# Two-layer trunk with a PEER expert mixer: the slot lookups of a pick go from GpSimd to VectorE, its second top-16 takes 112 candidates, and its dots are spread anew

### What is the reference?

```python
q = (xb @ w_q).reshape(PEER_CHUNK, PEER_HEADS, D_KEY)
s1 = jnp.einsum('thc,hkc->thk', q[..., :D_HALF], keys1)   # 128 keys
s2 = jnp.einsum('thc,hkc->thk', q[..., D_HALF:], keys2)   # 128 keys
v1, i1 = lax.top_k(s1, PEER_TOPK)                         # 16 of 128
v2, i2 = lax.top_k(s2, PEER_TOPK)
cand = (v1[..., :, None] + v2[..., None, :]).reshape(..., 256)
cand_idx = (i1[..., :, None] * N_KEYS + i2[..., None, :]).reshape(..., 256)
sc, j = lax.top_k(cand, PEER_TOPK)                        # 16 of 256 pairs
idx = jnp.take_along_axis(cand_idx, j, axis=-1)
g = jax.nn.softmax(sc, axis=-1)
act = jax.nn.gelu(jnp.einsum('thkd,td->thk', u[idx], xb))
out = jnp.einsum('thk,thkd->td', g * act, v[idx])
```

### Which lines change?

The pick is done by VectorE from end to end and `find_slots` on GpSimd is gone. The second top-16 looks at 4x16 + 12x4 = 112 pairs in place of 256. Every stage of a pick takes up to two dots in place of up to four, 20 a pick in place of 14; 15 lone dots follow in place of 5, and 33 in place of 55 stand in the scatter stage, so that none is left behind it (12 before). The weights of tile 1 are worked out in the middle of tile 2's first pick, those of tile 2 after ten of the lone dots.

```diff
+FULL_A, PART_B = 4, 4
+NCAND = FULL_A * TK + (TK - FULL_A) * PART_B
-DOTS_A_PICK = 14
-EXP_AFTER = [12, 40, 78]
-SL_AFTER = [56, 82]
+DOTS_A_PICK = 20
+EXP_AFTER = [12, 42, 76]
+SL_AFTER = [60, 82]
-LONE_DOTS = 5
+LONE_DOTS = 15
+DOTS_TO_WEIGH = 10
 def dots_at(b):
-    return 2 if (b - SCATTER_FROM) % 4 == 1 else 1
+    return 0 if (b - SCATTER_FROM) % 4 == 3 else 1
...
 # GpSimd: find_slots and its calls are gone; gathers stand alone
+            while sent[0] < SLOTS:
+                one_more()
+            for n in range(SLOTS, 2 * SLOTS):
                 gather(layer, n)
...
 # VectorE, pick()
-            steps.add(v.tensor_tensor(cand, V16[0:nr, 0:8:2, :].unsqueeze(3).to_broadcast([nr, 4, TK, TK]), ...
+            steps.add(v.tensor_tensor(full, V16[0:nr, 0:8:2, 0:FULL_A].unsqueeze(3).to_broadcast([nr, 4, FULL_A, TK]), ...
+            steps.add(v.tensor_tensor(part, V16[0:nr, 0:8:2, FULL_A:TK].unsqueeze(3).to_broadcast([nr, 4, TK - FULL_A, PART_B]), ...
...
-            steps.add(v.tensor_scalar(JB[0:nr, :], J[0:nr, :], 15, None, ALU.bitwise_and))
+            steps.add(v.tensor_scalar(JB[0:nr, :], J[0:nr, :], 2, None, ALU.logical_shift_right))
-            steps.add(v.tensor_copy(JAF[0:nr, :], JA[0:nr, :]))
-            steps.add(v.tensor_copy(JBF[0:nr, :], JB[0:nr, :]))
-            if n:
-                v.wait_ge(slots_found, n)
+            steps.add(v.scalar_tensor_tensor(out=JAF[0:nr, :], ...                 # four small operations
+            steps.add(v.tensor_scalar(JSF[0:nr, :], JAF[0:nr, :], ...
+            steps.add(v.scalar_tensor_tensor(out=JSF[0:nr, :], ...
+            steps.add(v.tensor_tensor(JBF[0:nr, :], J[0:nr, :], JSF[0:nr, :], ALU.subtract))
             ...                                                                    # the two 1024-wide hit masks, as before
+            for half in range(2):
+                steps.add(v.tensor_tensor(eq4, eq4, I16F[0:nr, n % 2, half:8:2, :]..., ALU.mult))
+            for half in range(2):
+                ins = v.tensor_reduce(out=SLN[0:nr, i, half, hh * 64:hh * 64 + 64], in_=EQ[0:nr, half, :, :], axis=AXX, op=ALU.add)
...
 # VectorE, picks()
+                    if p == 2 and left[0] == DOTS_A_PICK // 2:
+                        weigh(layer, 1)
-                    for _ in range(min(4, left[0])):
+                    for _ in range(2):
                         dot(layer, sent[0])
...
-                if p % 2 == 0:
-                    weigh(layer, p // 2)
-            weigh(layer, NT - 1)
+                if p == 0:
+                    weigh(layer, 0)
...
-            for _ in range(LONE_DOTS):
+            for n in range(LONE_DOTS):
+                if n == DOTS_TO_WEIGH:
+                    weigh(layer, NT - 1)
                 dot(layer, sent)
```

More of the change, by code:

```diff
@@ L61 @@
 GROUPS_TO = [0, GROUPS[0]]
-DOTS_A_PICK = 14
-EXP_AFTER = [12, 40, 78]
-SL_AFTER = [56, 82]
+DOTS_A_PICK = 20
+FIND_STEPS = 10
+EXP_AFTER = [12, 42, 76]
+SL_AFTER = [60, 82]
 SCATTER_FROM = 84
 HOTS = 4
-LONE_DOTS = 5
+LONE_DOTS = 15
+DOTS_TO_WEIGH = 10
 NORM_LOAD = 160
@@ L305, in trunk @@
     assert c[0] <= RING0
-    CAND = place("cand", [TT, 4, TK * TK], cell=[LNG_AT])
+    CAND = place("cand", [TT, 4, NCAND], cell=[LNG_AT])
     c = [Z0]
@@ L313, in trunk @@
     GS = place("g_sum", [TT, PH], cell=c)
+    JSF = place("pair_row_start", [TT, 64], cell=c)
     HOT0 = c[0]
@@ L623, in _ @@
                                  in_offset=bass.IndirectOffsetOnAxis(ap=PIDX[:, n:n + 1], axis=0)).then_inc(logf_loaded, 16)
[L625 to L641, removed]
         def gather(layer, n):
@@ L651, in experts @@
         def experts(layer):
-            find_slots(layer, 0, 0)
             g.wait_ge(idx_ready, 2 * layer + 1)
@@ L656, in experts, with one_more @@
                 gather(layer, n)
[L657 to L669, removed]
+            sent = [GRING]
+            def one_more():
+                if sent[0] == SLOTS // 2:
+                    g.wait_ge(idx_ready, 2 * layer + 2)
+                gather(layer, sent[0])
+                sent[0] += 1
+            while sent[0] < SLOTS:
+                one_more()
+            for n in range(SLOTS, 2 * SLOTS):
                 gather(layer, n)
@@ L1428, in pick @@
             top16(lambda r: SCR[i][0:nr, rows0 + r, :], lambda r, e: V16[0:nr, r, 8 * e:8 * e + 8], lambda r, e: I16[0:nr, r, 8 * e:8 * e + 8], 8)
-            cand = CAND[0:nr, :, :].rearrange("p h (a b) -> p h a b", a=TK)
+            full = CAND[0:nr, :, 0:FULL_A * TK].rearrange("p h (a b) -> p h a b", b=TK)
+            part = CAND[0:nr, :, FULL_A * TK:NCAND].rearrange("p h (a b) -> p h a b", b=PART_B)
             steps.wait()
[L1431 to L1434, removed]
+            steps.add(v.tensor_tensor(full, V16[0:nr, 0:8:2, 0:FULL_A].unsqueeze(3).to_broadcast([nr, 4, FULL_A, TK]),
+                                      V16[0:nr, 1:8:2, :].unsqueeze(2).to_broadcast([nr, 4, FULL_A, TK]), ALU.add))
+            steps.add(v.tensor_tensor(part, V16[0:nr, 0:8:2, FULL_A:TK].unsqueeze(3).to_broadcast([nr, 4, TK - FULL_A, PART_B]),
+                                      V16[0:nr, 1:8:2, 0:PART_B].unsqueeze(2).to_broadcast([nr, 4, TK - FULL_A, PART_B]), ALU.add))
             steps.add(v.tensor_copy(I16F[0:nr, n % 2, :, :], I16[0:nr, :, :]))
@@ L1449, in pick @@
             steps.wait()
-            steps.add(v.tensor_copy(JAF[0:nr, :], JA[0:nr, :]))
-            steps.add(v.tensor_copy(JBF[0:nr, :], JB[0:nr, :]))
-            if n:
-                v.wait_ge(slots_found, n)
+            steps.add(v.scalar_tensor_tensor(out=JAF[0:nr, :], in0=JB[0:nr, :], scalar=float(FULL_A * (TK - PART_B) // PART_B), in1=JA[0:nr, :],
+                                             op0=ALU.subtract, op1=ALU.max))
+            steps.wait()
+            steps.add(v.tensor_scalar(JSF[0:nr, :], JAF[0:nr, :], float(PART_B), float(FULL_A * (TK - PART_B)), ALU.mult, ALU.add))
+            steps.wait()
+            steps.add(v.scalar_tensor_tensor(out=JSF[0:nr, :], in0=JAF[0:nr, :], scalar=float(TK), in1=JSF[0:nr, :], op0=ALU.mult, op1=ALU.min))
+            steps.wait()
+            steps.add(v.tensor_tensor(JBF[0:nr, :], J[0:nr, :], JSF[0:nr, :], ALU.subtract))
             steps.wait()
@@ L1457, in pick @@
             v.tensor_tensor(EQ[0:nr, 1, :, :], JBF[0:nr, :].unsqueeze(2).to_broadcast([nr, 64, TK]), iota, ALU.is_equal).then_inc(pairs_ready, 1)
+            v.wait_ge(pairs_ready, n + 1)
+            steps.wait()
+            for half in range(2):
+                eq4 = EQ[0:nr, half, :, :].rearrange("p (h k) a -> p h k a", h=4)
+                steps.add(v.tensor_tensor(eq4, eq4, I16F[0:nr, n % 2, half:8:2, :].unsqueeze(2).to_broadcast([nr, 4, TK, TK]), ALU.mult))
+            steps.wait()
+            for half in range(2):
+                ins = v.tensor_reduce(out=SLN[0:nr, i, half, hh * 64:hh * 64 + 64], in_=EQ[0:nr, half, :, :], axis=AXX, op=ALU.add)
+                if half == 0:
+                    steps.add(ins)
+                else:
+                    ins.then_inc(slots_found, 1)
         def weigh(layer, i):
```

### What does the profiler show before the change?

One profiled execution on the slowest core, in us unless ns is written; L12 is line 12 of the kernel. 1 busy time (PEld: TensorE's weight loads), 2 busy tenths in 40 slices (PEclk: granted clock), 3 DMA queues, 4 the chain that ended last, 5 costly groups with the idle time before them and its releaser, 6 DMA issues. The chain is left out here.

```text
span 2276.7 us, 31004 instructions
## 1 busy us (share of the span) xinstructions
PE 2143.9 (94%) x11999; PEld 1912.5 (84%) x11999; DVE 1297.8 (57%) x2887; ACT 519.0 (23%) x1509; POOL 751.9 (33%) x710
## 2 busy tenths in 40 slices
PE   7899999799999999998989999999869999999993
PEld 5559999799999999994545555999869999999993
DVE  1636477759885555543123233747776997554557
ACT  1401111139960000000112120121105993000000
POOL 2001555444343333420021000154554544333332
PEclk9999999899999999998989999999979999999997
DMA  6140788678889999984342115078867999999995
GB/s 213 75 169 1 271 318 324 258 290 309 296 323 410 409 409 409 408 317 148 130 169 83 56 75 203 1 271 334 333 226 291 348 330 363 409 409 409 409 409 196
DMA packets 180387, 615.06 MB, mean 270 GB/s; under 512 B 19860, under 2 KB 21908, under 8 KB 179984
## 3 DMA queue, kind: packets, MB, share of 16 engines
q1 hardware_dynamic: 101392, 327.75, 38.1%
q0 software_dynamic: 78848, 285.31, 33.2%
HBM read 608.77 MB, written 4.22 MB: 269 GB/s over the span
## 5 line engine op out<-in xcount | busy, mean ns | idle before, releaser
L835 PE MATMUL bank<-x_transposed,expert_rows 128*128 128x208 f32 (+1 forms) x4096 | 711.4, 334 | 0.0
L864 PE MATMUL bank<-act,expert_rows 128*128 128x208 f32 (+1 forms) x4096 | 693.6, 333 | 3.2 <-DVE act L1540 2.9
L864 PEld LDWEIGHTS bank<-act,expert_rows 128*128 128x128 f32 x4096 | 692.8, 190 | 3.8 <-DVE act L1540 3.2
L835 PEld LDWEIGHTS bank<-x_transposed,expert_rows 128*128 128x128 f32 x4096 | 692.8, 191 | 0.3 <-issue 0.2
L1492 DVE SCALAR_TENSOR_TENSOR x_nat<-gathered_rows,gather_w,x_nat 128x1024 f32<-128x1024 f32 x256 | 328.7, 1284 | 294.9 <-DMA gathered_rows<-peer_v,gather_idx 293.9
L1484 DVE CUSTOM_DVE_ANT_0 gathered_rows<-gathered_rows,x_nat 128x1024 f32<-128x1024 f32 x256 | 329.8, 1304 | 178.1 <-DMA gathered_rows<-peer_u,gather_idx 177.8
L648 POOL DMA_INDIRECT gathered_rows<-peer_u,gather_idx x256 | 292.1, 1141 | 388.8 <-DVE u_dot_x L1484 296.1
L648 POOL DMA_INDIRECT gathered_rows<-peer_v,gather_idx x256 | 244.5, 955 | 387.4 <-DVE x_nat L1492 363.5
L633 POOL TENSOR_TENSOR hit<-hit,top_idx_f 128x1024 f32<-128x1024 f32 (+2 forms) x24 | 58.4, 2434 | 448.4 <-DVE hit L1457 448.4
L1109 ACT ACTIVATE hot_b<-hot_b,slots_t 128x128 f32<-128x128 f32 x400 | 164.9, 482 | 3.3
L1020 ACT ACTIVATE ln_std<-ln_mean_var 128x1 f32<-128x1 f32 (+2 forms) x12 | 2.4, 204 | 706.5 <-DVE ln_mean_var L1280 706.5
(11 more groups left out here) (245 smaller groups left out, 1560.5 us busy)
## 6 DMA issues: line engine op xcount, KB each, us to landing
expert_rows<-peer_u_t SPq DMA_DIRECT2D x256, 512.0 KB, 6.1
expert_rows<-peer_v SPq DMA_DIRECT2D x256, 512.0 KB, 8.1
peer_w_q<-peer_w_q SPq DMA_DIRECT2D x8, 2048.0 KB, 18.0
fox_w_in<-fox_w_in SPq DMA_DIRECT2D x6, 2048.0 KB, 8.0
rg_w_in<-rg_w_in SPq DMA_DIRECT2D x4, 2048.0 KB, 17.5
rg_w_out<-rg_w_out SPq DMA_DIRECT2D x1, 4096.0 KB, 12.8
gathered_rows<-peer_u,gather_idx POOLq DMA_INDIRECT x256, 7.6
gathered_rows<-peer_v,gather_idx POOLq DMA_INDIRECT x256, 11.2
```

The costliest lines, as they stand in the source:

```text
L835: last = pe.matmul(ps(name, 128, 0, TDS[layer]), lhsT=EXP[slot][:, c * 128:c * 128 + 128], rhs=XT[:, c, N0:N0 + TDS[layer]], start=c == 0, ...
L864: last = pe.matmul(ps(name, 128, 0, TDS[layer]), lhsT=EXP[slot][:, c * 128:c * 128 + 128], rhs=ACTS[:, b, 0:TDS[layer]], start=b == 0, sto ...
```

### How long did it take before?

| what | value |
|---|---|
| device time, median of three | 2279.53 us |
| the profiled execution: its time, its span | 2278.47 us, 2276.7 us |
| mean granted TensorE clock | 0.97 |
| busy: PE, DVE, ACT, POOL | 2143.9, 1297.8, 519.0, 751.9 us |
| u part of layer 1 begins; scatter done | 1494.48 us; 1901 us |
| v part of layer 1 on TensorE begins; ends | 1903.93 us; 1987.68 + 249.87 us |
| tile 0's last add and layer norm of layer 1 done, on DVE | 2256.9 us |
| DVE adding gathered rows (L1492), 256 of them | 328.7 us busy, 294.9 us idle before them |
| GpSimd slot products (L633) and sums (L636) | 58.4 and 92.7 us busy |

### Faster or slower?

The edit saved 0.99% of the run time.

| | before | changed |
|---|---|---|
| median of four runs, one chip | 2280.22 us (2276.52 to 2281.5) | 2257.29 us (2253.72 to 2260.05) |
| ratio | | 0.9901, 95% interval 0.9885 to 0.9916 |
| the profiled execution's span | 2276.7 us | 2257.8 us |

A forecast was written before the change was run, and what follows sets the result against it. TensorE, busy 94% of the span, was taken to set the end. Gains of 12 us (layer 0), 15 us (layer 1) and 19 us (the last output's wait) sum to 46 us, giving 2233 us, between 2216 and 2256.

The forecast's parts named there:

- 27 us of the u part: TensorE's waits before slot transposes: 15 us to be gained in layer 1 and 12 in layer 0.
- The end: Last output transposes: TensorE's 20.8 us wait falls to about 2, as no dots delay tile 0's additions; 19 us gained.
- Tile 1's transposes: Two TensorE waits, 27.6 us in layer 1 and 14.4 in layer 0, should vanish with earlier weights and transposes four blocks later.
- The length of a pick: VectorE's pick: 24 us without dots, 50 to 53 us with its 20, where it took about 57.
- The 24 us of VectorE's own work: Estimated length of one pick on VectorE without its dots: 24 us.
- Tile 2's weights in layer 1: Ready at about 1725 us, ten lone dots included, against transposes at 1741.5 before; 15 us gained.
- Layer 0: Wait before slot transposes in layer 0: 12 of its 14.4 us should be kept as gain.
- The strongest way to slower: Gathers don't overlap picks: 72 us each, tile 2's transposes 60 us later per layer, about 2340 us; slower had chance 0.04.

### Why was the prediction wrong: 27 us of the u part never came?

**The outcome and its cause.** The change gained 22.9 us (2280.22 to 2257.29 us), and the cause is one part of it: the twelve dots that stood behind the scatter are done before it. From the start of the last v part to the end the traces show 372.8 us before and 351.2 us after, 21.6 us less, while TensorE reaches that v part 2.7 us later than before. With twelve dots put back behind the scatter and nothing else changed the kernel took 2277.13 us, within 3.1 us of the kernel before, and TensorE waited 17.4 us for tile 0's additions again.

**The end: right.** The prediction had TensorE's wait of 20.8 us before the last transposes shrink to about 2, worth 19 us. The wait is gone, and the stretch is 21.6 us shorter.

**Tile 1's transposes: right as far as it goes.** Their two waits, 27.6 and 14.4 us, were forecast to vanish because the weights come in the middle of tile 2's first pick and the transposes four blocks later. They did: in layer 1 they ran 16.9 us earlier. The prediction also said that the gain lasts only if tile 2's transposes come earlier too, and that is where it ended.

**The length of a pick: the step that failed.** It was put at 50 to 53 us with its 20 dots, against about 57 before. The traces show 55.9 us, and 56.7 before. The 24 us of VectorE's own work were about right (47.1 us busy less 20 dots of 1.22 us leaves 22.7 us). With dots of 1.3 us the two make 50 us, so the estimate had 0 to 3 us of a pick for waits for gathered rows; they took 8.4 us (25.3 in three picks), and 14.4 before. It put them down to GpSimd's slot work, and did not add up what the DMA engines would have to move. With 20 rows and the 21 or 22 expert blocks that TensorE takes meanwhile they move 390 GB/s over a pick at a full share. In the stretch where the dots wait, one every 2.56 us, it is 409 GB/s, as much as in the v parts; at the start of a pick, where the rows in the ring cover the dots, it is less (349 GB/s from 1616 to 1634 us). An estimate from these figures, one block for each 2.6 us and 0.524 MB a transfer: a pick of 50 us would need some 411 GB/s from end to end, one of 53 us some 400. Two runs show that rows and not VectorE set this pace: with all 256 pairs again, 2.6 us more of VectorE's work a pick, a pick still took 54.8 to 56.6 us and the kernel 2253.87 us, while the waits for rows fell by as much as the work grew; with 14 dots a pick it fell to 43.5 us, 12.3 us less for dots that cost VectorE 7.3.

**Tile 2's weights in layer 1: 17 us off.** They were forecast at about 1725 us and came at 1742, against 1741.5 before, so the 15 us of that term were nothing and TensorE waited 30.8 us there. The ten dots in front of them were in the estimate; at 1.3 us each they leave its last pick to end at about 1712 us, where it ended at 1725.9, 14 us later after four picks put 3 to 6 us too short each. The ten dots took 15.3 us, 2 more than their 13, as some waited for rows.

**Layer 0: 12 us forecast, 1.8 at the start of its v part.** There too the wait moved from tile 1's to tile 2's transposes (14.4 us became 10.4 us). Of the 5.2 us that TensorE was ahead there, 3.4 were gone at the v part: after the stop the two blocks ahead of the scatter took 8.5 us where they had taken 5.8, at a granted clock of 0.50 at first (1.2 of 2.4 GHz) where it had been 1.00, and TensorE then waited 0.5 us for VectorE's first one-hot block. In layer 1 the same two blocks took 7.5 us against 5.5. Two or three microseconds a layer went that way that the sum did not have. The 1.8 us that were left went before layer 1's u part: 96 matmuls between the two mixers took 43.7 us where they had taken 41.4, at a granted clock of 0.94 in place of 1.00; no run shows why.

**The strongest way to slower** was that gathers stand still during the picks and a pick takes 72 us. It did not happen: 20 rows came in within a pick of 55.9 us. Late gathers were the right thing to fear, though. With the lookups put back on GpSimd a pick took 61 us and the kernel 2305.68 us, slower than before.

**What the parts are worth, by runs.** Moving the lookups to VectorE, the 112 pairs and the dots spread over all stages of a pick together shorten one of 14 dots from 56.7 to 43.5 us; no run parts them. The change spent this on six more dots a pick and on ten more lone dots ahead of the scatter. With 14 dots a pick and 55 in the scatter stage the kernel took 2215.71 us, 42 us under the changed one; with 20 a pick, no lone dots and 48 in the scatter stage, 2230.02 us. Moving tile 2's weights ahead of all fifteen lone dots made it slower, 2268.47 us: the transposes came 12.4 us earlier, but the first one-hot block still waited for all fifteen, and came 8.9 us later, as the first gather behind the weights was issued late.

### What carries over to other kernels?

Work that fills the gaps of an engine's row is free only while its operands come in time: before adding to it, add up what the DMA engines move in that stretch, for this stream and the others, and see whether the result is under what they reach elsewhere in the same trace. A wait that is removed in an ordered stream reappears at the next point that needs the same late engine, so the time of the last such point must be forecast, not the sum of the waits. And the dots that were free in the scatter stage (55 of them) were not free in front of it: put filler where the engine that sets the end does not wait for what follows it.

### What did the runs show of the hardware that was not expected?

- The issue of a gather on GpSimd takes 0.94 us when nothing runs beside it. Where VectorE worked out tile 2's softmax weights and then ran dots back to back, an issue beside those dots mostly took 3.9 to 7.5 us: 5.12 us in both layers with the weights ahead of the lone dots, 5.12 us in both layers with 14 dots a pick, 5.16 us in layer 0 of the kernel before, 7.54 us in layer 0 with 256 pairs, 3.88 us in layer 0 of the changed kernel (but 1.58 us in its layer 1, where the second of the dots had to wait). Behind five such dots that followed a pick's sums, without the weights in front of them, it took 1.69 us. The Trainium skill ("SBUF — State Buffer", Who interferes with whom) says that a VectorE instruction with two SBUF inputs contends with GpSimd instructions that read SBUF, and (Summary: rules for kernel authors) that the second of them to issue is blocked until the first finishes. A dot has two such inputs, and the traces agree with it in kind; that it can last several instructions in a row, and why it does in one order and not in the other, stays open.
- A dot took 1308 ns on average in layer 1 of the kernel before and 1220 ns in the changed one; with the lookups back on GpSimd and nothing else changed it took 1365 ns. Some dots beside GpSimd's sums took 3.1 to 3.4 us before the change.
- A pick took 55.9 us with 112 pairs and 55.7 us with 256, with 2.6 us more work on VectorE: over three picks the work grew by 7.8 us and the waits for rows fell by 7.8.
